# An SSD layer's output steps of the first chunk, reordered on VectorE and ScalarE

### What does this kernel compute?

```python
proj = h @ w_in                                  # 1024 -> 6208: z, x, B, C, dt
xbc = silu(dwconv3(xbc, conv_w, 1, L) + conv_b)
decay = exp(where(causal, la_cum[l] - la_cum[s], -inf))
y_diag = einsum(decay * (C @ B.T), x * dt)       # within a chunk
y_off  = einsum(C, h_in, exp(la_cum))            # from the chunk's incoming state
y = y_f + flip(y_b) + d_skip * xs
y = y * silu(z)
yg = y * rsqrt(mean(y * y over the group) + EPS) * norm_g
return yg @ w_out
```

### What was edited?

In the lists of BODY, VectorE's yt0 moves from behind G2 to ahead of fin1, ya0 from behind G3 to ahead of M4, and lo2 from ahead of yt1 to behind tap2. On ScalarE sq0 and yn0 move ahead of exp4, and hi2 moves behind cen2. LAST is not touched, nor is any step's own code.

```diff
             "ACT": """
                 dtm0 tok0 cbc0 tok1 tok2 exp0 dtm1 tok3 tok4 exp1 hev0 cbc1 cen0 hi0 dtm2 tanh0 exp2 cen1 hi1 dtm3 scev0 exp3 tanh1 dtm4
-                exp4 hi2 cen2 sq0 yn0 ytev0
+                sq0 yn0 exp4 cen2 hi2 ytev0
                 tanh2 cen3 sq1 hi3 yn1 tanh3 ztanh0 ytev1 sq2 ztanh1 yn2 ztanh2 ytev2 sq3 yn3 sq4 ztanh3 yn4 ytev3 ztanh4 hi4 ytev4
                 hi5
                 """.split(),
             "DVE": """
-                M0 M1 G0 G1 cbd0 tap0 hup0 M2 fin0 lo0 hup1 M3 hup2 lo1 tap1 fin1 G2 yt0 M4 G3 ya0 lo2 yt1 tap2 ya1 fin2 tap3
+                M0 M1 G0 G1 cbd0 tap0 hup0 M2 fin0 lo0 hup1 M3 hup2 lo1 tap1 yt0 fin1 G2 ya0 M4 G3 yt1 tap2 lo2 ya1 fin2 tap3
                 yt2 G4 sz0 lo3 ya2 yt3 fin3 sz1 sz2 ya3 ya4 sz3 sz4 lo4 lo5
                 """.split(),
```

### What did one profiled run look like?

The page is one execution under the profiler, slowest core; times in us unless marked ns, Lnnn a source line. Parts: engine busy times, 40 slices in busy tenths (PEclk is TensorE's granted clock), DMA queues, the critical chain, the costliest instruction groups (busy, mean ns, idle before and its releaser), DMA issues.

```text
span 1176.9 us, 19282 instructions
## 1 busy us (share of the span) xinstructions
PE 1113.4 (95%) x7195; PEld 1040.3 (88%) x7195; DVE 747.5 (64%) x1277; ACT 508.8 (43%) x1024; POOL 255.0 (22%) x383
## 2 busy tenths in 40 slices
PE   5899999999999999999899999999999999879997
PEld 3799999999999988888899999999999999867785
DVE  1655434767575433647869696969696978766444
ACT  5322222121212133335565666666656666565321
POOL 1200000000000000012033443444443444443001
PEclk8899999999999999999999999999999999989999
DMA  9753122344444252214325343434343424272702
GB/s 314 247 154 108 53 89 89 108 136 152 150 136 143 72 203 84 84 36 161 82 92 137 87 134 104 130 108 130 108 125 100 129 83 132 81 261 92 287 19 90
DMA packets 177880, 148.06 MB, mean 126 GB/s; under 512 B 7004, under 2 KB 156868, under 8 KB 177428
## 3 DMA queue, kind: packets, MB, share of 16 engines
q1 hardware_dynamic: 172772, 130.08, 35.9%
q0 software_dynamic: 4608, 16.83, 4.3%
q10 hardware_dynamic: 432, 0.21, 0.1%
HBM read 134.32 MB, written 12.78 MB: 125 GB/s over the span
## 4 chain that ended last, share of the span: by engine, by line
PE 65%; DVE 14%; ACT 11%; issue 5%; DMA 3%; POOL 2%; SPq 0%; DVEq 0%; ACTq 0%; POOLq 0%
PE PS L295 27%; PE PS L491 15%; PE PS L1372 9%; DVE big L1582 3%; DVE big L1559 3%; PE PS L1358 2%; ACT big L1493 2%; ACT big L1505 2%; PE PS L1431 2%; ACT w_hi L262 1%; PE PS L741 1%; DMA big<-y_scr 1%; DMA big<-l_scr 1%; PE PS L1133 1%; DVE w_lo L268 1%
## 5 line engine op out<-in xcount | busy, mean ns | idle before, releaser
L268 DVE TENSOR_TENSOR w_lo<-raw_w,w_hi 128x1024 fp32r<-128x1024 f32 x128 | 162.2, 1269 | 87.7 <-ACT w_hi L262 86.1
L262 ACT ACTIVATE w_hi<-raw_w 128x1024 fp32r<-128x1024 f32 x128 | 134.4, 1052 | 109.8 <-PE PS L295 72.2
L295 PE MATMUL PS<-h_hi,w_hi 128*128 128x320 f32 x720 | 164.8, 310 | 0.0
L295 PE MATMUL PS<-h_lo,w_hi 128*128 128x320 f32 x720 | 164.1, 309 | 0.0
L295 PE MATMUL PS<-h_hi,w_lo 128*128 128x320 f32 x720 | 164.0, 309 | 0.0
L295 PEld LDWEIGHTS PS<-h_hi,w_hi 128*128 128x128 f32 x720 | 120.0, 188 | 3.4 <-ACT big L950 2.5
L295 PEld LDWEIGHTS PS<-h_hi,w_lo 128*128 128x128 f32 x720 | 120.4, 188 | 0.0
L295 PEld LDWEIGHTS PS<-h_lo,w_hi 128*128 128x128 f32 x720 | 120.3, 188 | 0.0
L1358 PE MATMUL PS<-h_hi,w_hi 128*128 128x320 f32 x480 | 118.2, 327 | 0.0
L1358 PE MATMUL PS<-h_hi,w_lo 128*128 128x320 f32 x480 | 109.4, 309 | 0.0
L1358 PE MATMUL PS<-h_lo,w_hi 128*128 128x320 f32 x480 | 109.2, 309 | 0.0
(11 more groups left out here) (234 smaller groups left out, 2299.1 us busy)
## 6 DMA issues: line engine op xcount, KB each, us to landing
raw_w<-in_fc_w_in_dram SPq DMA_DIRECT2D x48, 512.0 KB, 4.4
raw_w<-in_ssd_w_in_dram SPq DMA_DIRECT2D x48, 512.0 KB, 5.0
big<-l_scr SPq DMA_DIRECT2D x40, 512.0 KB, 4.5
big<-in_w_mod_dram POOLq DMA_DIRECT2D x16, 1024.0 KB, 5.4
big<-in_w_mod_dram SPq DMA_DIRECT2D x16, 512.0 KB, 8.2
raw_w<-in_fc_w_out_dram SPq DMA_DIRECT2D x16, 512.0 KB, 3.6
raw_w<-in_ssd_w_out_dram SPq DMA_DIRECT2D x16, 512.0 KB, 8.1
y_scr<-big SPq DMA_DIRECT2D x40, 128.0 KB, 1.8
```

Of the source, the lines that this page charges most:

```text
L262: act.activation(w_hi[:, slot, :], raw_w[:, slot, :], ACT.Copy).then_inc(hi_ready, 1)
L268: dve.tensor_tensor(w_lo[:, slot, :], raw_w[:, slot, :], w_hi[:, slot, :].bitcast(F32), ALU.subtract).then_inc(lo_ready, 1)
L295: mm = pe.matmul(PS[:, 2 * pair + s, 0:HALF], w[:, slot, ws], h[:, kt, s * HALF:(s + 1) * HALF], start=(kt == 0 and n == 0), stop=(kt == K ...
```

### How fast was the old version?

| | before |
|---|---|
| time, median of 3 (range) | 1177.71 us (1177.1 to 1178.65) |
| profiled execution, time and span | 1178.75 us, span 1176.9 us |
| PE, DVE, ACT, POOL busy, share of the span | 95%, 64%, 43%, 22% |
| mean granted TensorE clock | 0.986 |
| one group, 721.30 to 782.70: PE, DVE, ACT, POOL busy | 58.91, 49.13, 38.60, 26.04 us of 61.40 |

### Faster or slower?

The edit cost 0.52% of the run time.

| | before | after |
|---|---|---|
| time, median (range) | 1177.59 us (1177.04 to 1178.65, 6 runs) | 1183.68 us (1182.3 to 1185.94, 6 runs) |
| span of the profiled execution | 1176.9 us | 1182.2 us |
| one group of the loop (from one group's L1587 row to the next) | 61.4 us | 62.1 us |

The kernel became slower: ratio 1.0052, 95% interval 1.0039 to 1.0065. Unrounded, a group grew by 0.73 us. Seven of them make 5.1 of the 5.3 us by which the span grew, and the last transpose of the seventh group does begin 5.05 us later (1030.07 against 1025.02), so the loss lies in the groups whose lists were changed.

What follows compares the result with a forecast made beforehand. It took TensorE to work almost without a gap, its largest wait 1.70 us per group; of this some 1.1 us stays won at the second Z tile, then 0.6, or 4.2 us in seven groups: 1173.5 us, in 1167.5 to 1178.5.

Steps and rivals of the forecast that it cites:

- the first transpose no longer waits: TensorE ahead of YT0: the whole 1.70 us wait goes, in seven groups at most 11.9 us.
- near 754: ScalarE's scaling yn0: forecast to end near 754 on the profile's clock, before TensorE asks for it.
- I take tap3 as about unmoved: VectorE's tap3, needed by TensorE's second Z tile: no earlier or later, leaving some 1.1 us of the 1.70.
- The way to the other side: GpSimd's sum slows under fin1 and G2; M4 to tap3 move over 1 us later: 1181 us; slower 0.12.
- half the gain for the chains of the second and third chunk: ytev1 and yn2, with hardly any slack, take half of 1.1 us, leaving 0.6 us per group.

### Why was the prediction wrong?

It forecast 1173.5 us, faster; measured were 1183.68 us against 1177.59 us before, 0.52% slower.

In what follows, times "after tap1" count from the end of tap1, VectorE's last step ahead of the changed ones.

**Right: the first transpose no longer waits.** It said that the 1.70 us that TensorE waited per group ahead of the first chunk's transpose would go. They went: that transpose begins 9.16 us after tap1 instead of 11.00. But the scaling yn0 ended 8.4 us after tap1, where the forecast "near 754", in a group with tap1's end at 746.99, means 7.0. Most of that is G2, slowed by GpSimd's sum: with the sum's adds cut to 4 columns yn0 ended 7.4 us after tap1. TensorE did not need it before 9.16, so that cost nothing there.

**Wrong: "I take tap3 as about unmoved".** This is the step that failed. TensorE's second Z tile needs tap3, and the forecast let TensorE keep 1.1 us there (0.9 by its own row: that tile began at 764.78, not at 765.03). In fact tap3 ended 1.17 us later after tap1 (18.04 against 16.87), TensorE waited 0.78 us there, and by the fourth chunk's output matmuls it was 0.42 us behind the kernel before. Two things were put at nothing. The prediction saw that cen2 stands behind yn0 and exp4 but did not add up that chain. After G2 it is dtm4 1.65, sq0 0.6, the power with its waits 1.5, yn0 0.5, exp4 1.3 and cen2 0.9 us (6.1 in all, as the records overlap a little), so cen2 ended 10.34 us after tap1 where it ended 9.12 before, and VectorE, whose list had nothing else there, stood idle 2.33 us ahead of tap2. And lo2, 1.2 us of VectorE's time, was moved from ahead of tap2 to between tap2 and tap3. That is free only if tap2 moves forward into the room that lo2 left; it could not, for it waited for cen2 and began 0.26 us later than before, and lo2 made up the other 0.91 us of tap3's delay.

**The main cause of the slowdown** is this order on ScalarE: cen2, which needs nothing from the first chunk, is kept behind the wait for GpSimd's power, yn0 and exp4, and the path to TensorE's second Z tile (cen2, tap2, lo2, tap3) runs through it. With cen2 alone moved ahead of yn0, the rest of the change kept, the idle time ahead of tap2 was gone and the kernel took 1167.93 us, 0.9% less than the kernel before.

**What it takes together with.** GpSimd's sum now runs beside fin1 and G2, and G2 stands at the head of that chain: its two operations took 2.34 us instead of 1.37. Neither the order nor the slow G2 makes cen2 late by much without the other. It ended 9.12 us after tap1 in the kernel before, 9.16 with ScalarE's old order and the slow G2, 9.37 with the new order and the sum's adds cut to 4 columns (G2 at 1.37 us again), and 10.34 with both. With the old order the slow G2 does cen2 no harm, because M4 gave back 1.40 us (2.53 to 1.13) and there exp4, which waits for M4, comes first. No one of the three is the loss by itself: with cen2 early, lo2 between the taps and the slow G2 left in place, the kernel took 1167.93 us; with lo2 put back ahead of tap2, and hi2 into ScalarE's wait, 1176.98 us; with the sum cut, 1176.48 us. cen2's place is worth more than twice either of the others.

**The way to the other side.** The prediction gave the slowed sum as the way to a slower kernel, at 1181 us, with a chance of 0.12 for slower. It was right in what sets it off, and gave about half of the loss that came (3.3 of 6.1 us). The path was another: it expected M4 to come over 1 us later, but M4 ended 6.11 us after tap1 against 6.07 before, and the delay went through dtm4, sq0 and the power.

**Not reached: half the gain for the chains of the second and third chunk.** The forecast took 0.6 us per group for them. With cen2 early, TensorE was 1.85 us ahead at the first transpose and still 1.55 at the last one, so at most 0.3 went to them. The changed kernel was 0.31 us behind at the second Z tile (18.10 us after tap1 against 17.79) and 0.74 at the last transpose. These two chains fit the difference, for the fourth chunk's output matmuls and the third chunk's transpose each begin 0.05 us after ytev1 and yn2 end, but no run tested it by itself.

**ScalarE's part is not wrong as such.** With VectorE's new list and ScalarE's old one the kernel took 1179.90 us, also slower than before, and the wait at the first transpose was back at 1.72 us. The gain needs yn0 early and cen2 not late.

### What carries over to other kernels?

When a step is moved forward on an in-order engine, add up what its own waits put in front of everything that it overtakes, and follow the overtaken step to the next wait of the engine that bounds: the first transpose came 1.84 us earlier, and at the end of the group TensorE was 0.74 us behind. If the step that was moved forward waits on another engine, look for independent work whose input is ready to stand in that gap; here the place of one name in a list was worth about 16 us (1183.68 to 1167.93). And compare milestones from a common event rather than sums of idle time: TensorE's listed waits fell from 1.70 to 1.33 us in the group that grew by 0.73 us, since the ends of its matmuls are modelled in the profile and short waits do not show.

### What did the runs show of the hardware?

Whether VectorE and GpSimd slow each other goes with what they read. M's four operations, with two inputs in SBUF, took 2.53 us beside GpSimd's sum and 1.13 us without it; G2's took 1.23 and 1.11 us beside it, 0.68 and 0.69 without. tap2, one input of which is in PSUM, took 2.54 us in the kernel before, beside GpSimd's second sum, and 2.55 us after, clear of it. The Trainium skill, page "SBUF — State Buffer", section "Who interferes with whom", says that a VectorE instruction with two SBUF inputs contends with a GpSimd instruction that reads SBUF, and one with at most one such input outside the two-port modes does not; these rows agree.

Which side pays differs. GpSimd's two adds took 0.73 and 0.74 us with VectorE idle. Beside M4 they took 0.78 and 0.74, and only M4 was slowed. Beside fin1 and G2 they took 1.32 and 1.07, and both sides were slowed. Beside lo2, in the run with ScalarE's old list, the second sum's last add took 1.66 us and lo2 1.22, as long as without it. The power of a single column took 0.55 us beside yt1, one input of which is in PSUM, and 1.01 us beginning beside G3, which was not slowed (0.68 and 0.69 us). Why the one or the other side pays is not shown here.

It was not GpSimd's being busy alone that slowed VectorE: with 4 columns in place of 256 its adds still took 0.78 and 0.53 us, in part beside G2, and G2 was not slowed.
